# Hybrid encoder layer on eight cores: final scaling a block later, weight sums and router batches reordered, prefetches moved

## The edit

In the expert stage the last scaling of a block's rows and their scatter become `fin2`, issued one block later; the rows get ten buffers for eight, and gathers run six blocks ahead. In the router stage a tile's norm is issued behind the next tile's output projection, the batches are 9, 8, 8 and 7 tiles for 8, 8, 8, 5 and 3, part of the record arithmetic goes from DVE to POOL, at most 10 steps for 14 are issued for a tile, and the state of a batch has two buffers. The first three x tiles and the weights of experts 0 to 3 are loaded at the end of the scan. In the first program the sums of a W_in piece are issued ahead of the conversions of the pieces before, the first tile is normed and transposed within the loop, and the stores of the state-space tables are issued one tile earlier, ahead of later loads. `m_d` has a new layout with half the stores.

```diff
-RB = 8
+RB = 9
@@ state-space table stores and M0
-    m_d = nc.dram_tensor("m_d", [128, 16, 256], BF16).ap()
+    m_d = nc.dram_tensor("m_d", [8, 32, 8, 256], BF16).ap()
...
-                    for h_ in range(2):
-                        for s_ in range(8):
-                            P.dma("sp", m_d[16 * s_:16 * s_ + 16].rearrange("h (k q) m -> q h k m", q=2)[q, :, 4 * h_:4 * h_ + 4], Tp[h_][16 * q:16 * q + 16, :, 112 - 16 * s_:368 - 16 * s_], reads=[Tp[h_]], sigbuf=sdb[3])
+
+                for h_ in range(2):
+                    for s_ in range(8):
+                        P.dma("sp", m_d[s_, :, 4 * h_:4 * h_ + 4], Tp[h_][0:32, :, 112 - 16 * s_:368 - 16 * s_], reads=[Tp[h_]], sigbuf=sdb[3])
@@ W_in loop (w_red is the pair of sums that w_conv began with)
             for i_ in range(32):
-                while sst and tD < 6.0 + 2.3 * i_:
+                while sst and tD < 6.0 + 1.9 * i_:
                     est, st_fn = sst.pop(0)
                     st_fn()
                     tD += est
-                w_conv(i_)
+                w_red(i_)
                 if i_ % 4 == 2:
-                    tD = max(tD, 6.0 + 2.3 * i_) + 1.4
-                if i_ + 6 < 32:
-                    w_load(i_ + 6)
+                    tD = max(tD, 6.0 + 1.9 * i_) + 1.4
+                for j_ in ([i_ - 2, i_] if i_ % 4 == 0 and i_ else [i_] if i_ % 4 != 2 else []) + ([30] if i_ == 31 else []):
+                    w_conv(j_)
+                    if j_ + 6 < 32:
+                        w_load(j_ + 6)
...
+                if i_ == 18:
+                    norm1(0)
+                    norm2(0)
+                if i_ == 22:
+                    trA(0)
@@ tile loop
-                if t + 2 < NT:
+                if t + 2 < NT and t != 1:
                     load_x(t + 2)
                 if t == 0:
                     z_store()
+                    load_x(3)
+                    s5_store()
+                    after(mxb[0], sbufs)
...
-                if t == 1:
-                    s5_store()
-                    after(mxb[0], sbufs)
@@ end of the scan (y_move is split into y_store, issued behind stY, and y_load)
+            for i in range(3):
+                P.dmaf("sp", lambda e, i=i: e.dma_start(out=carve("rx", xtr[:], 6144 * i, [128, 1536], F32)[:, 0:D], in_=xv[i // 2, i % 2]), sigbuf=xpf, extra=[lastY[0]])
+            for q in range(4):
+                P.dmaf("sp", lambda e, q=q: e.dma_start(out=wrg[:, 6144 * q:6144 * q + 6144], in_=we[q]), sigbuf=wpf, extra=[lastY[0], lastW[0]] + yst + yl[0] + yl[1])
@@ router stage
-            BN = [8, 8, 8, 5, 3]
-            BS = [0, 8, 16, 24, 29]
+            BN = [9, 8, 8, 7]
+            BS = [0, 9, 17, 25]
...
             for i in range(32 + 4):
-                if 1 <= i <= 32:
-                    norm_t(i - 1)
                 if i < 32:
                     if i + 3 < 32:
                         load_x(i + 3)
                     out_proj(i)
-                if 6 <= i < 14 and i % 2 == 0:
-                    q = i // 2 - 3
-                    P.dma("sp", wrg[:, 6144 * q:6144 * q + 6144], we[q], sigbuf=wpf)
+                if 1 <= i <= 32:
+                    norm_t(i - 1)
...
-                while pend and n_ < 14:
+                while pend and n_ < 10:
                     st_ = pend.pop(0)
                     if st_ is None:
-                        if i < 30:
+                        if i < 33:
                             break
@@ expert stage
             def fin(b):
-                rb, s_ = rows[b % 8], st[b % 2]
+                rb, s_ = rows[b % 10], st[b % 2]
                 V(lambda e: e.tensor_tensor(rb[:, 0:D], rb[:, 0:D], psD[:], ALU.add), [rb, psD], [rb])
                 P.op("act", lambda e: e.activation(junk[:], rb[:, 0:D], AF.Square, accum_out=s_[:, 0:1]), [rb], [junk, s_])
                 P.op("pool", lambda e: e.tensor_scalar(s_[:, 1:2], s_[:, 0:1], 1.0 / D, EPS, ALU.mult, ALU.add), [s_], [s_])
                 P.op("pool", lambda e: e.tensor_tensor(s_[:, 2:3], s_[:, 1:2], mhalf[:], ALU.pow), [s_, mhalf], [s_])
+
+            def fin2(b):
+                rb, s_ = rows[b % 10], st[b % 2]
                 V(lambda e: e.scalar_tensor_tensor(rb[:, 0:D], rb[:, 0:D], s_[:, 2:3], gfin_s[:], ALU.mult, ALU.mult), [rb, s_, gfin_s], [rb])
...
-            for b in range(5):
+            for b in range(6):
                 gl = gather(b)
...
                     fin(b - 1)
-                if b + 5 < MB:
-                    gather(b + 5)
+                if b >= 2:
+                    fin2(b - 2)
+                if b + 6 < MB:
+                    gather(b + 6)
+            fin2(MB - 1)
```

More of the change, by code:

```diff
@@ L314, in build_nc @@
         hiw = wrg[:, 38912:49152]
-        M0 = carve("M0", xtr[:], 0, [128, 16, 256], BF16)
+        M0 = carve("M0", xtr[:], 0, [128, 2, 8, 256], BF16)
         CZ = carve("CZ", xtr[:], 8192, [128, 2, 8, 2, 256], BF16)
@@ L604, in w_load, with w_red @@
                 P.dma("sp", sv[:, 0:w], win_v[:, c, c0:c0 + w], writes=[sb])
-            def w_conv(i_):
+            def w_red(i_):
                 c, pi_, c0, w, sb, sv = w_piece(i_)
@@ L612, in w_conv @@
                     P.op("dve", lambda e: e.tensor_scalar(w_[:, 1, :], w_[:, 0, :], -1.0 / 128, None, ALU.mult), [w_], [w_])
+            def w_conv(i_):
+                c, pi_, c0, w, sb, sv = w_piece(i_)
+                if pi_ == 2:
+                    v3 = sv[:, 0:768].rearrange("p (h e) -> p h e", h=NH)
+                    w_ = wm[c % 2]
                     def cv(e):
@@ L621, in w_conv @@
                     P.op("act", lambda e: e.activation(Win[:, c, c0:c0 + w], sv[:, 0:w], AF.Copy), [sb], [Win])
[L623 to L631, removed]
-                while sst and tD < 6.0 + 2.3 * i_:
-                    est, st_fn = sst.pop(0)
-                    st_fn()
-                    tD += est
-                w_conv(i_)
-                if i_ % 4 == 2:
-                    tD = max(tD, 6.0 + 2.3 * i_) + 1.4
-                if i_ + 6 < 32:
-                    w_load(i_ + 6)
[L641 to L649, removed]
             conv = []
@@ L813, in trY @@
                 P.op("act", lambda e: e.activation(mixedT[:, 2:8, 128 * t:128 * (t + 1)], pt[:, 0:6, :], AF.Copy), [pt], [mxb[t]])
-            norm1(0)
-            norm2(0)
+            tD = 5.0
+            for i_ in range(6):
+                w_load(i_)
+            P.dma("sp", Bs[:].rearrange("p k r h -> p (k r h)"), Bc[:, :], writes=[Bs])
+            P.dma("sp", Cs[:].rearrange("p k r h -> p (k r h)"), Cc[:, :], writes=[Cs])
+            P.dma("sp", Ds[:], Dc[:, :], writes=[Ds])
+            P.dma("sp", idf2[:], identf[:, :], writes=[idf2])
+            P.dma("sp", wst[:].rearrange("p (c f) -> p c f", c=2), w_glu.rearrange("(c p) f -> p c f", p=128), writes=[wst])
+            for i_ in range(32):
+                while sst and tD < 6.0 + 1.9 * i_:
+                    est, st_fn = sst.pop(0)
+                    st_fn()
+                    tD += est
+                w_red(i_)
+                if i_ % 4 == 2:
+                    tD = max(tD, 6.0 + 1.9 * i_) + 1.4
[3 more added lines that the diff above has]
+                        w_load(j_ + 6)
+                if i_ == 3:
+                    load_x(0)
+                    P.dma("sp", gm[:], gmixb[:, :], writes=[gm])
+                if i_ == 18:
[3 more added lines that the diff above has]
+                    trA(0)
+                if i_ == 8:
+                    P.op("act", lambda e: e.activation(ident[:], idf2[:], AF.Copy), [idf2], [ident])
+                    P.op("act", lambda e: e.activation(wglu_s[:], wst[:].rearrange("p (c f) -> p c f", c=2), AF.Copy), [wst], [wglu_s])
+            P.dma("sp", mask_s[:], maskT.rearrange("p (h i) -> p h i", h=NH), writes=[mask_s])
+            load_x(1)
+            load_tab(0)
             while len(sst) > 62:
                 sst.pop(0)[1]()
-            trA(0)
             norm1(1)
@@ L848, in build_nc @@
                     after(M0, xb[0:2])
-                    P.dma("sp", M0[:], m_d[:, :, :], writes=[M0], sigbuf=wlb)
+                    for q in range(2):
+                        P.dmaf("sp", lambda e, q=q: e.dma_start(out=M0[:, q].rearrange("p k m -> p (k m)"), in_=m_d[:, 16 * q:16 * q + 16].rearrange("s h k m -> s h (k m)")), sigbuf=wlb, extra=M0.rd + [M0.lw] if M0.lw is not None else M0.rd)
                     proj_u(t)
@@ L977, in stV @@
                 P.op("pool", lambda e: e.tensor_tensor(m_[:, 1, :], c_[:, 1, :], s_[:, 0, :], ALU.subtract), [c_, s_, m_], [m_])
+            wpf = Buf("wpf", None)
+            lastW, lastY, yst = [None], [None], []
             def stW(k):
@@ L983, in stW @@
                 P.op("dve", lambda e: e.tensor_tensor(c_[:], w_[:], bcC(k), ALU.mult), [w_], [c_])
-                P.op("dve", lambda e: e.tensor_tensor(s_[:], w_[:], bcS(k), ALU.mult), [w_], [s_])
+                lastW[0] = P.op("dve", lambda e: e.tensor_tensor(s_[:], w_[:], bcS(k), ALU.mult), [w_], [s_])
```

(75 more changed lines are left out.)

## The computation

```python
h = concat([meta, x])                                   # 16 + 4096 rows, d = 1024, f32
u, q, k, v, g = split(rms_norm(h, g_mix) @ w_in)        # 1024 x 3328
mixed = concat([s5_mixer(u), retention_mixer(q, k, v, g)])
h = h + mixed @ w_out
t = rms_norm(h, g_ffn)
# router: best of 4 groups (softmax weight), then top 2 of its 4 experts
for e in 16 experts:
    act = silu(t @ w_gate[e]) * (t @ w_up[e]) * combine[:, e]   # 1024 x 256 each
    moe += act @ w_down[e]                                      # 256 x 1024
h = h + moe
return rms_norm(h, g_final)[16:]
```

## Where the time went without the edit

| what | value |
|---|---|
| time, median of 3 | 1520.91 us (1520.57 to 1533.44) |
| profiled execution | 1528.57 us, span of its slowest core 1526.7 us |
| busy over the span | PE 68%, DVE 56%, ACT 36%, POOL 36% |
| first program, loading of W_in | 0 to about 90 us |
| projection and retention | about 90 to 720 us |
| state-space scan and gate | about 720 to 880 us |
| router stage | about 880 to 1050 us |
| expert stage | 1050 to 1527 us |

### One profiled run, no edit

The page is one execution under the profiler, slowest core; times in us unless marked ns, Lnnn a source line. Parts: engine busy times, 40 slices in busy tenths (PEclk is TensorE's granted clock), DMA queues, the critical chain, the costliest instruction groups (busy, mean ns, idle before and its releaser), DMA issues. The chain is left out here.

```text
span 1526.7 us, 25330 instructions; the slowest of 8 cores (1506.6 to 1526.7 us)
## 1 busy us (share of the span) xinstructions
PE 1044.0 (68%) x7119; PEld 586.6 (38%) x7119; DVE 853.8 (56%) x1648; ACT 553.6 (36%) x979; POOL 547.3 (36%) x778
## 2 busy tenths in 40 slices
PE   0165877888888888883538876730677777777773
PEld 0033444445544445552324543420333434444341
DVE  4854777766666666663834454564244444444443
ACT  5543433444444444442223332320233333333331
POOL 2032454444445454343611112324233333333331
PEclk9988998899999999996869989865899999999997
DMA  7778655546686566128845997821735546333100
GB/s 225 216 155 155 140 118 110 90 105 144 146 175 129 121 130 153 58 98 161 219 95 187 297 276 220 208 84 21 281 111 215 185 137 253 131 131 114 47 1 0
DMA packets 120117, 222.97 MB, mean 146 GB/s; under 512 B 33088, under 2 KB 79296, under 8 KB 117424
## 3 DMA queue, kind: packets, MB, share of 16 engines
q1 hardware_dynamic: 60544, 148.26, 31.7%
q0 software_dynamic: 57424, 70.29, 22.7%
q10 hardware_dynamic: 2016, 2.80, 0.8%
HBM read 878.01 MB, written 92.80 MB: 636 GB/s over the span
## 5 line engine op out<-in xcount | busy, mean ns | idle before, releaser
L710 PE MATMUL g4psP<-g3wrg 128*128 128x512 bf16 x1584 | 391.9, 393 | 29.5 <-DVE g4un L719 15.5
L710 PEld LDWEIGHTS g4psP<-g3wrg 128*128 128x128 bf16 x1584 | 150.5, 101 | 188.7 <-issue 54.3
L1380 PE MATMUL g8psGU<-g3wrg,g2mixedT 128*128 x880 | 210.5, 383 | 4.0 <-ACT g2mixedT L1368 4.0
L1421 PE MATMUL g8psD<-g3wrg,g8aT 128*128 x440 | 105.5, 383 | 98.0 <-DVE g8aT L1409 98.0
L1434 DVE SCALAR_TENSOR_TENSOR g2mixedT<-g2mixedT,g8st 128x1024 f32<-128x1024 f32 x55 | 70.6, 1284 | 143.3 <-POOL g8st L1433 143.3
L720 POOL TENSOR_TENSOR g4un<-g4un 128x512 bf16<-128x512 f32 x99 | 128.3, 1296 | 54.5 <-DVE g4un L719 46.0
L1085 PE MATMUL g7psD<-g3wrg,g2mixedT 128*128 128x512 bf16 x512 | 127.0, 406 | 15.3 <-DVE g3wrg L1088 9.7
L1431 ACT ACTIVATE g2mixedT<-g2mixedT 128x1024 bf16<-128x1024 f32 x55 | 58.1, 1057 | 200.7 <-DVE g2mixedT L1430 200.7
L1380 PEld LDWEIGHTS g8psGU<-g3wrg,g2mixedT 128*128 128x128 bf16 x880 | 84.5, 99 | 97.0 <-issue 7.9
L801 DVE SCALAR_TENSOR_TENSOR g4un<-g4psO,g4gst,g4un 128x128 bf16<-128x128 f32 x198 | 69.4, 350 | 87.3 <-POOL g4gst L795 73.0
L221 POOL DMA_INDIRECT out<-g2mixedT,g8ids x55 | 59.1, 1075 | 127.5 <-DVE g8aT L1409 106.7
(11 more groups left out here) (270 smaller groups left out, 1884.2 us busy)
## 6 DMA issues: line engine op xcount, KB each, us to landing
g3wrg<-we SPq DMA_DIRECT2D x108, 6144.0 KB
g3wrg<-x SPq DMA_DIRECT2D x53, 512.0 KB, 7.3
g3wrg<-ropeT SPq DMA_DIRECT2D x33, 768.0 KB, 6.5
tab<-g3wrg SPq DMA_DIRECT2D x22, 768.0 KB, 9.2
g3wrg<-we SPq DMA_DIRECT2D x8, 1536.0 KB, 15.5
we<-w_gate POOLq DMA_DIRECT2D x32, 256.0 KB, 6.3
we<-w_up POOLq DMA_DIRECT2D x32, 256.0 KB, 7.0
we<-w_down POOLq DMA_DIRECT2D x16, 512.0 KB, 9.7
```

The costliest lines, as they stand in the source:

```text
L710: ins = e.matmul(ps[:], aT_[:, c, :], Win[:, c, c0:c0 + 512], start=(c == 0), stop=(c == 7))
L1380: ins = e.matmul(pg[:, j, :], tb[:, c, :], wsl(sl[j], 512 * c), start=(c == 0), stop=(c == 7))
L1421: ins = e.matmul(psD[:, half * 512:(half + 1) * 512], ab[:, q, :], wsl(sl[j], 4096 + 1024 * f + 512 * half), start=(q == 0), stop=(q == 3))
```

## Timing with the edit

The kernel now needs 10.0% less time.

The kernel takes 1372.38 us (median of 1371.24, 1372.38 and 1429.98) for 1520.91 before, so 148.5 us less: ratio 0.900, 95% interval 0.889 to 0.910. The execution of 1429.98 us ran in a slower state, with eight to ten hundredths less granted clock on every core, and is left out of the ratio. The profiled execution took 1371.24 us, with a span of 1369.7 us on its slowest core, core 6, which is also the slowest of the profile before (1526.7 us).

A forecast was written before the change was run, and what follows sets the result against it. Expert blocks were taken as bound by TensorE's 5.93 us and a nearly equal DVE chain. Gains 73 + 10 + 2 + 5 = 90 us, less about 9 for clock, gave 1440 us, range 1405 to 1468.

The forecast's parts named there:

- the moved loads: Earlier x rows and expert weights: claimed to move load rather than remove it, worth 2 us.
- a loss of clock: Whole kernel: about 9 us set against the gains for a clock that may fall below 1.00 when PE is denser.
- the final scaling of the expert stage: Expert stage: scaling issued a block later lets DVE run without a wait; 1.4 us x 52 = 73 us.
- the size of the router stage: Router stage: norm moved behind next tile's sum, its power wait 26.8 us in all; 10 us taken off.
- The larger last batch: Router stage: last batch has seven tiles instead of three, adding four scatters at its end, about a microsecond each.
- the strongest way to a slower kernel: Expert stage: mean clock 0.70 makes 5.93 us a block 8.5; 1564 us with nothing won elsewhere; slower overall given 0.03.
- The length of a block: Expert stage: about 6.25 us a block from 7.66, activation, sum, scaling and copy chaining nearly as long as PE's round.
- The stages ahead of the router: Kernel start, while W_in streams in: sums ahead of conversion and an earlier first tile give perhaps 5 us.

## Afterwards

### Why the prediction was wrong

The forecast was 1440 us with a range of 1405 to 1468; the kernel takes 1372.38 us. The direction and the main mechanism were right, the size was not: 81 us were expected and 148.5 came. On the profiled core the difference is 157.0 us, 76 more than the forecast. Of these 76 us, 36 belong to the router stage (12 forecast with the moved loads, 48.1 measured with the end of routing), 21 to the stages ahead of it (5 forecast, 26.3 measured), 9 to a loss of clock that was subtracted and did not come, and 9.5 to the expert stage (73 forecast, 82.5 measured).

**The main cause, by the traces, is the final scaling of the expert stage, 82.5 of the 157.0 us.** It was forecast that the scaling, which waited for the power and so held back the copy that the next down product needs, would go from DVE's path when issued a block later. PE's wait for that copy fell from 98.0 us in 54 blocks to 3.3 us, and 82.5 us are gone from the stage; the difference to 94.7 is mainly the new 11.9 us wait for expert weights. This was read from the traces; no kernel with the scaling moved alone was measured, so what the two added row buffers and the deeper gathers contribute is not shown, and the trace before has no wait of PE for gathered rows. These rows of the kernel before show that the copy was held and not late: the transposes that it reads were through at 1294.37 us, and it started 3.17 us later, at 1297.54, as the scaling of 1.28 us that had begun at 1296.34 came to its end.

```profile
1293.98 0.39 PE L1406 MATMUL g8psA<-g1ident,g8act 128*128 128x128 bf16 x4
...
1297.54 0.42 DVE L1409 COPY g8aT<-g8psA 128x512 bf16<-128x512 bf16 x1
```

The Trainium skill, PSUM — Partial Sum Buffer, section "Engine vs sequencer instructions", states that the vector engine's queue is a strict FIFO. The trace agrees: the copy came right behind the scaling, both with the 2.53 us wait and without it.

**The step that failed was the size of the router stage: 10 us expected, 46.7 measured.** The forecast took the stage as 160 us from 900 us on, read the norm's wait for the power from one row of 26.8 us, and took off 10 us without working out what became of the rest of that row. The output projections begin at 806.5 us, so 93.5 us of them lay ahead of the 160 us, whose last 59 us lay behind the last of them; and 53.5 us lay ahead of the window of that row (860 to 1065 us). Besides, 8 of the 24 waits are in another row, since two of the six row buffers have another name. These are all the rows of that wait over the whole stretch before:

```profile
DVE g3wrg L1096 <- POOL g7st L1091: 45.7, 16, 8.8
DVE g7row L1096 <- POOL g7st L1091: 13.8, 8, 2.6
```

59.5 us, of which 0.4 are left after. On PE's side the 46.7 us can be added up. Before, PE waited for DVE in these rows:

```profile
PE g7psT L1106 <- DVE g3wrg L1096: 23.8, 14, 6.6
PE g7psD L1085 <- DVE g3wrg L1088: 9.7, 11, 3.9
PE g7psT L1106 <- DVE g7row L1096: 7.8, 6, 3.7
PE g7psR L1122 <- DVE g7rt L1156: 1.1, 3, 0.6
PE g7psD L1085 <- DVE g7row L1088: 1.0, 4, 0.3
PE g7psD L1085 <- DVE g7rt L1154: 0.7, 2, 0.3
```

and after in these:

```profile
PE g7psT L1133 <- DVE g7rt L1179: 4.1, 2, 2.1
PE g7psT L1133 <- DVE g3wrg L1123: 3.8, 2, 2.0
PE g7psT L1133 <- DVE g7rt L1198: 2.3, 2, 1.6
PE g7psP L1219 <- DVE g7oh L1215: 0.3, 1, 0.3
```

That is 44.1 us before and 10.5 us after, 33.6 us less. PE's busy time in the stretch falls by 13.0 us for the same work (150.65 to 137.63 us) at a granted clock of 0.96 for 0.91. Together they are 46.6 us. So two things happened: DVE hardly holds PE any more, and PE, which waits less, was granted 2.4 GHz for more of the stretch. How much of the 13.0 us is the clock's is not shown: summed by group of lines the matmuls took 159.0 us before and 151.2 after, 7.8 less, and the rest lies in how much neighbouring matmuls overlap in the profile.

Which edit of the router stage brings how much is only in part read from the traces. Tiles without routing steps went from 4.9 to 4.1 us, which is the order of norm and sum. The long distances between two sums, where most routing steps stand, went from about 8.7 us (ten of them) to about 6.3 us (eight); there the order, the limit of 10 steps for 14 and the record arithmetic on POOL act together. DVE's waits for x tiles, 6.8 us in all, are gone, and the loads of four experts are no longer among the x loads; that the one follows from the other is not shown. After, one wait of 4.1 us came before a sum, whose releaser the profile only calls remote. This split is open.

**The larger last batch shows no net cost.** Four more scatters were expected to take some 4 us behind the last tile. From the last output projection to the first gate product it is 73.4 us for 74.8, while DVE is busy 28.9 us there for 35.4 and POOL 36.8 for 28.0. What the batch cost and what shorter work on DVE gave back is not separated.

**The clock did not fall.** Some 9 us were set aside for a lower clock when PE is denser, and the strongest way to a slower kernel was a clock of 0.70 in the expert stage. It was 0.98 with PE busy 321.88 of 339.80 us, for 0.99 before with 323.18 of 421.20. In both stages that became dense the clock stayed within a hundredth or rose. It was low where PE did less: 0.53 between the two stages, with PE busy 8.43 of 73.40 us, and 0.71 to 0.83 in the scan from 700 to 760 us, with PE busy 29.8 of 60 us.

**The length of a block came out right by luck.** 6.25 us was forecast, on the ground that DVE's chain would be nearly as long as PE's round. The two are about equally long, as was said, but both are shorter, 5.85 to 5.91 us. The mean of all blocks is 6.29 us because of waits that the forecast did not have, above all the two for expert weights. That 82.5 us came for 73 is mostly because the mean before was 7.80 us and not the 7.66 us of the one block that was read, and because there are 55 blocks where 52 were counted.

**The stages ahead of the router gave 26.3 us for 5 expected.** Start to first projection: 7.1 us for 5. For projection and retention and for the scan the forecast had nothing, and gave no reason for it. A stall was overlooked in projection and retention: early in the stretch PE stood for 11 us before, behind an ACT copy that waited for the stores of a state-space table, which read the memory that the copy writes.

```profile
ACT g2mixedT L813 <- DMA m_d<-g2mixedT: 12.0, 1, 12.0
```

The change issues these stores a tile earlier, from 98.7 instead of 110.7 us, and 16 of them for 32; after, ACT has no such wait, and the stretch is 12.2 us shorter. On the other cores the wait was 5.2 to 8.2 us, and on one absent, and the median stretch is 5.1 us shorter. The moved stores have a price that core 6 does not show: the loads of a rope table are now issued behind them, and on core 5 DVE waited 21.8 us for one after the change, with the first of these loads issued at 122.28 us, right behind stores issued from 107.37 to 122.12 us.

```profile
DVE g4un L697 <- DMA g3wrg<-ropeT: 21.8, 1, 21.8
```

That core's stretch became 19.7 us longer. That the order of the issues made this wait is read from the trace and not shown by a run. In the scan, PE's wait for the results that come back through DRAM falls, as ACT's wait behind it shows, from 18.2 to 10.8 us; this agrees with the 7.0 us of the stretch and with stores issued a step earlier, and no more than that is shown.

### What to carry to other kernels

Where an engine waits in the middle of its own program order for a result that makes a round over other engines, look at what stands behind it: DVE was busy half of the time in the expert stage, yet one 1.28 us operation, issued before its input was ready, stood ahead of what PE waited for, 1.8 us a block (98.0 us in 54). Issue such an operation one iteration later, behind the work that others wait for. When you price it, find the stage's bounds by the first and last instruction of its lines, and add all rows of the same wait, whatever their buffer is called.

### What the hardware showed that was not expected

With less waiting, PE's busy time in the router stage's output projections fell too: by 13.0 of 150.65 us for the same work, at a granted clock of 0.96 for 0.91. A term for the clock belonged in the sum with the other sign.

At its new pace the expert stage also waits for data. Two conditional loads of expert weights held PE for 11.9 us in all, and the distances between down products have two outliers, 14.48 and 13.10 us, beside the usual 5.9. The other cores have 2.2 to 11.9 us of this wait. The chain of waits around the first:

```profile
1078.14 28.38 DMA g3wrg<-we
1106.52 0.33 issue
1106.85 3.57 PE g8psGU L1408 x8
```

The eight matmuls behind the pause take 3.57 us where 1.73 is usual in this chain, at a granted clock of 0.50 (1107 to 1110 us): the clock had dropped while PE stood, so a wait costs more than its own length. While PE stood (1098 to 1107 us) the DMA engines of this core were busy 99% of the time and moved 354 GB/s; over the whole 28.38 us they moved 316 GB/s. All eight cores load weights in this stage. The Trainium skill, HBM Reference, section "Specifications (TRN2)", gives about 358 GB/s as the share of one of two cores on a memory domain. The 354 GB/s of the pause come near it, but stretches of under a microsecond reach 440, so the trace does not show whether the memory, the DMA engines, or the loads ahead of this one set the 28.38 us.
